# Mean square of the output projection by eight accumulating ones-matmuls instead of a strided sum and one

## The chip, the core and the metric

One NeuronCore of a Trainium2 chip runs the kernel, written in Bass: five engines (TensorE, VectorE, ScalarE, GpSimd, and SyncE, which only issues DMA transfers), each with its own program and held together by semaphores. The metric is the time of one execution on the device in microseconds; lower is better.

## The reference, cut to what matters

The kernel computes one layer of a hybrid decoder on 2048 prompt tokens and 8 sample tokens. After the two groups of heads (gated DeltaNet and dilated attention) their outputs, 1024 channels per token, go through the output projection. What surrounds the change is this part:

```python
def rmsnorm(x, g):
    xf = x.astype(jnp.float32)
    y = xf * lax.rsqrt(jnp.mean(xf * xf, axis=-1, keepdims=True) + RMS_EPS)
    return (y * g.astype(jnp.float32)).astype(x.dtype)
...
    mix = jnp.concatenate([o_dn.reshape(B, S, DN_V), o_at.astype(x.dtype).reshape(B, S, AT_W)], axis=-1) @ w_out
    x = x + rmsnorm(mix, g_post_mix)
    gt, up = jnp.split(rmsnorm(x, g_pre_ffn) @ w_gate_up, 2, axis=-1)
```

So each token needs two mean squares over 1024 channels here: that of the product `mix`, and that of the new `x`.

## The kernel before, in words

The program is a row of stages, one function each, with a barrier of all engines between them: input projection (tiles named `pa_...`), sample DeltaNet (`sd_`), DeltaNet and attention (`pb_`), merge and sample attention (`pm_`, `sa_`), **output projection (`pc_`)**, gate and up (`pd_`), down projection (`pe_`), embedding gate (`pf_`). Activations are held transposed, with channels on the 128 partitions and tokens along the free dimension: a block is `[128, KD=8, TB=412]`, and NB=5 blocks hold the 2048+8 tokens, padded to 2060. A sum over channels is therefore a sum over the 8 tiles of a block and then over the 128 partitions.

`output_projection` (line 1785) works on the five blocks with these programs:

- **SyncE** loads `mix` and `x` blocks and stores the results `x1` and `h2`.
- **GpSimd** makes the low part of each split block, `mix_lo` (line 1882). The block's products start with a wait for it (line 1951).
- **ScalarE** makes `mix_hi` (line 1904), evacuates each of the eight products to `out` (line 1918), squares `out` and later `x` into the one tile `sq` (lines 1920 and 1924), and takes the square roots (lines 1922 and 1926). The split of the block after next comes first in line, between the second root of one block and the evacuations of the following one.
- **TensorE** makes eight products per block (called product 0 to product 7 below), each of 24 matmuls of 128x412 (lines 78 to 80, through `hi_lo_products`; operands are rounded to `float32r` and split in a high and a low part). The two means of block b-1 stand inside block b: `mean(2b-2)` ahead of product 2, `mean(2b-1)` ahead of product 7. Product 7 waits for the evacuation of product 0 of its block (there are seven banks), and product 0 of a block for all eight of the block before. The means of the last block stand behind everything.
- **VectorE** sums the squares over the 8 tiles with a strided reduce (line 1980), takes the reciprocal of the root (line 1982), scales (lines 1988 and 1996, eight instructions each) and adds the residual (line 1993), twice in this form per block.

The mean itself is one `float32` matmul with a 128x128 matrix of 1/1024, which sums over the partitions and leaves the result on all of them:

```python
            def mean(n):
                pe.wait_ge(sums_done, n + 1)
                pe.matmul(mean_ps[:, 0:TB], ones_mean[:, :], ssum[:, :], start=True, stop=True).then_inc(means_done, 1)
```

`ssum` holds first the sums (from VectorE) and then the roots (from ScalarE, line 1922 or 1926).

Of the kernel before, what the change touches and what calls it, by code (L numbers as in the profile page):

```python
# [23 lines left out]
ALU = mybir.AluOpType  # L24
ACT = mybir.ActivationFunctionType
AX_X = mybir.AxisListType.X
# [5 lines left out]
TB = 412  # L32
NB = 5
TOK = NB * TB
KD = D // P
# [13 lines left out]
def allocators(nc, ctx):  # L49

    semaphores = []

    def sbuf(name, shape, dtype):
        return ctx.enter_context(nc.sbuf_tensor(name, shape, dtype))

    def psum(name, shape, dtype):
        return ctx.enter_context(nc.psum_tensor(name, shape, dtype))

    def sem(name):
        semaphores.append(nc.alloc_semaphore(name))  # L60
        return semaphores[-1]

    def clear():
        nc.clear_and_free_semaphores(semaphores)
        nc.all_engine_barrier()

    ctx.callback(clear)
    return sbuf, psum, sem
# [7 lines left out]
def hi_lo_products(pe, out, w_hi, w_lo, a_hi, a_lo, first, last):  # L76
# [1 line left out]
    pe.matmul(out, w_hi, a_hi, start=first, stop=False)  # L78
    pe.matmul(out, w_lo, a_hi, start=False, stop=False)  # L79
    return pe.matmul(out, w_hi, a_lo, start=False, stop=last)  # L80

N_DN, N_Z, N_AT = 12, 4, 12
# [5 lines left out]
def norm_and_input_projection(nc, t):  # L90


    with ExitStack() as ctx:
# [289 lines left out]
        def _(dve):  # L383
# [58 lines left out]
            def attn_tile(c, par, first, parts):  # L442
                if first:
                    dve.wait_ge(z_stored[par], 16 * (N_Z // 2))
                else:
                    dve.wait_ge(at_stored[par], landed(c - A0 - 2, par, 3))
                for b in range(NB):
                    dve.wait_ge(proj_done, c * NB + (b + 1))
                    dve.tensor_copy(raw[par][0:parts, b * TB:(b + 1) * TB],
                                    proj_ps[0:parts, b, 0:TB]).then_inc(evacuated, 1)  # L450
                if parts == P:
                    dve.wait_ge(evacuated, (c - (N_Z - 1)) * NB)
                    dve.tensor_copy(res[par][:, 0:S].rearrange("p (r m) -> p r m", r=4),
                                    raw[par][:, 0:S].rearrange("p (m r) -> p r m", r=4)).then_inc(perm4_done, 1)
# [5 lines left out]
                attn_tile(i, 0, False, P)  # L460
                attn_tile(i + 1, 1, False, P)
            attn_tile(NT, 0, False, 36)

CH = P
# [667 lines left out]
            finish(NC - 1)  # L1134

QB = S // P
FLAT = P * 384

# [632 lines left out]
            act_samples(act)  # L1773

def blocks(engine, step):

    step(0, 0, True)
    with engine.Fori(1, (NB + 1) // 2) as j:  # L1780
        step(2 * j - 1, 1, False)
        step(2 * j, 0, False)


def output_projection(nc, t):


    with ExitStack() as ctx:
        sbuf, psum, sem = allocators(nc, ctx)
# [8 lines left out]
        sq = sbuf("pc_sq", [P, KD, TB], F32)  # L1798
        ssum = sbuf("pc_ssum", [P, TB], F32)
# [3 lines left out]
        ones_mean = sbuf("pc_ones", [P, P], F32)  # L1803
        prod_ps = psum("pc_prod", [P, 7, 512], F32)
        mean_ps = psum("pc_mean", [P, 512], F32)
# [9 lines left out]
        prod_done = sem("pc_prod_done")  # L1815
        bank_read = sem("pc_bank_read")
        squares_done = sem("pc_squares_done")
        sums_done = sem("pc_sums_done")
        means_done = sem("pc_means_done")
        roots_done = sem("pc_roots_done")  # L1820
        recips_done = sem("pc_recips_done")
        scaled_done = sem("pc_scaled_done")
        x1_done = sem("pc_x1_done")
        h2_done = sem("pc_h2_done")
# [71 lines left out]
        @block.scalar  # L1896
        def _(act):
            act.wait_ge(consts_set, 2)

            def split_mix(b, par):  # L1900
                act.wait_ge(mix_loaded, 16 * b + 16)
                if not isinstance(b, int):
                    act.wait_ge(prod_done, b * KD - KD)
                act.activation(mix_hi[:, par], mix[:, :, :], ACT.Copy).then_inc(mix_hi_done, 1)

            def split_w(j, par):
                act.wait_ge(w_loaded[par], landed(j, par))
                act.activation(w_hi[:, bass.ds(j, 1), :], w_raw[:, par:par + 1, :], ACT.Copy).then_inc(w_hi_done, 1)

            split_mix(0, 0)  # L1910
            for_pairs(act, KD, split_w)

            def block_work(b, par):
                if not isinstance(b, int):
                    act.wait_ge(stored[par], landed(b, par, 2) - 32)
                for j in range(KD):
                    act.wait_ge(prod_done, b * KD + (j + 1))
                    act.activation(out[:, par, j, :], prod_ps[:, j % 7, 0:TB], ACT.Copy).then_inc(bank_read, 1)
                act.wait_ge(bank_read, b * KD + KD)
                act.activation(sq[:, :, :], out[:, par], ACT.Square).then_inc(squares_done, 1)  # L1920
                act.wait_ge(means_done, 2 * b + 1)
                act.activation(ssum[:, :], mean_ps[:, 0:TB], ACT.Sqrt, bias=eps[:, 0:1]).then_inc(roots_done, 1)
                act.wait_ge(x1_done, b + 1)
                act.activation(sq[:, :, :], x[:, par], ACT.Square).then_inc(squares_done, 1)
                act.wait_ge(means_done, 2 * b + 2)
                act.activation(ssum[:, :], mean_ps[:, 0:TB], ACT.Sqrt, bias=eps[:, 0:1]).then_inc(roots_done, 1)


            split_mix(1, 1)
            block_work(0, 0)  # L1930
            with act.Fori(1, NB // 2) as j:
                split_mix(2 * j, 0)
                block_work(2 * j - 1, 1)
                split_mix(2 * j + 1, 1)
                block_work(2 * j, 0)
            split_mix(NB - 1, 0)
            act.wait_ge(stored[1], 32)
            block_work(NB - 2, 1)
            act.wait_ge(stored[0], 64)
            block_work(NB - 1, 0)  # L1940

        @block.tensor
        def _(pe):
            pe.wait_ge(consts_set, 2)

            def mean(n):
                pe.wait_ge(sums_done, n + 1)
                pe.matmul(mean_ps[:, 0:TB], ones_mean[:, :], ssum[:, :], start=True, stop=True).then_inc(means_done, 1)

            def block_products(b, par, first):  # L1950
                pe.wait_ge(mix_lo_done, b + 1)
                for j in range(KD):
                    if first:
                        pe.wait_ge(w_lo_done, j + 1)
                    if not first and j == 2:
                        mean(2 * b - 2)
                    if not first and j == 7:
                        mean(2 * b - 1)
                    if j == 7:
                        pe.wait_ge(bank_read, b * KD + 1)  # L1960
                    elif not first:
                        pe.wait_ge(bank_read, b * KD + (j - 7 if j else 0))
                    for k in range(KD):
                        w = slice(k * P, (k + 1) * P)
                        mm = hi_lo_products(pe, prod_ps[:, j % 7, 0:TB], w_hi[:, j, w], w_lo[:, j, w],
                                            mix_hi[:, par, k, :], mix_lo[:, par, k, :], k == 0, k == KD - 1)
                    mm.then_inc(prod_done, 1)

            blocks(pe, block_products)
            mean(2 * NB - 2)  # L1970
            mean(2 * NB - 1)

        @block.vector
        def _(dve):
            dve.wait_ge(gains_loaded, 32)

            def rms(n):

                dve.wait_ge(squares_done, n + 1)
                dve.tensor_reduce(ssum[:, :], sq[:, :, :].rearrange("p k t -> p t k"), AX_X, ALU.add).then_inc(sums_done, 1)  # L1980
                dve.wait_ge(roots_done, n + 1)
                dve.reciprocal(rstd[:, :], ssum[:, :]).then_inc(recips_done, 1)
                dve.wait_ge(recips_done, n + 1)

            def norms(b, par, first):
                rms(2 * b)
                for k in range(KD):
                    m = dve.scalar_tensor_tensor(out[:, par, k, :], out[:, par, k, :], gains[:, 0, k:k + 1],
                                                 rstd[:, :], ALU.mult, ALU.mult)
                m.then_inc(scaled_done, 1)  # L1990
                dve.wait_ge(x_loaded[par], landed(b, par))
                dve.wait_ge(scaled_done, b + 1)
                dve.tensor_tensor(x[:, par], x[:, par], out[:, par], ALU.add).then_inc(x1_done, 1)
                rms(2 * b + 1)
                for k in range(KD):
                    m = dve.scalar_tensor_tensor(out[:, par, k, :], x[:, par, k, :], gains[:, 1, k:k + 1],
                                                 rstd[:, :], ALU.mult, ALU.mult)
                m.then_inc(h2_done, 1)

            blocks(dve, norms)  # L2000

def wait_at_least(engine, semaphore, value):
# [5 lines left out]
def gate_and_up(nc, t, shifted):  # L2010


    with ExitStack() as ctx:
# [117 lines left out]
        def _(dve):  # L2131
# [15 lines left out]
            hidden_tile(0)  # L2147
            with dve.Fori(1, KF) as j:
                hidden_tile(j)

KH = KF // 2
# [2 lines left out]
def down_projection(nc, t):  # L2156


    with ExitStack() as ctx:
# [168 lines left out]
        def _(dve):  # L2328
# [25 lines left out]
                split_a(b + 1)  # L2354
                norm(b)
            norm(NB - 1)

def embedding_gate(nc, t):  # L2360
# [249 lines left out]
            block_work(NB - 1, 0, False)  # L2610

def wait_for_caches(nc, shifted):
    with nc.Block() as block:

# [14 lines left out]
def build(nc, t):  # L2631
    for name, shape in SCRATCH.items():
        t[name] = nc.dram_tensor("scratch_" + name, list(shape), F32, kind="Internal").ap()
    with nc.semaphore("caches_shifted") as shifted:
# [6 lines left out]
        down_projection(nc, t)  # L2641
        embedding_gate(nc, t)
        wait_for_caches(nc, shifted)

def tiles_of(w, k, n):
# [77 lines left out]
```

## Time and profile before

| what | value |
|---|---|
| median of 3 runs | 4524.89 us (4519.2 to 4528.29) |
| span of the profiled execution | 4524.1 us |
| TensorE busy, share of the span | 3799.9 us, 84% |
| VectorE busy | 1573.8 us, 35% |
| ScalarE busy | 1172.7 us, 26% |
| GpSimd busy | 895.9 us, 20% |
| mean granted TensorE clock, share of full speed | 0.907 |

For the profiled execution only its span is given, which agrees with the median to 0.8 us. The output projection occupies some 290 us of it, from about 2279 us to about 2570 us after the start. A whole-kernel share says little about one stage: what counts there is which wait ends last in that stretch. In a row of the timeline the first number is the start in us from the start of the span, the second how long the row took; a number in brackets is how long the engine had been idle before it, with what ended that. A `float32` matmul shows as two records of TensorE; a `float32r` one (the products) as one.

### The profile page before, as it was taken

The page shows a single profiled execution, that of the slowest core. Times are in us where ns is not written, and L with a number is a line of the kernel's source. Part 1 is how long each engine was busy: PE and PEld are TensorE (multiplying, and loading weights), DVE is VectorE, ACT ScalarE, POOL GpSimd, SP SyncE. Part 2 cuts the span into 40 slices and gives each one's busy share as a digit, 9 for nine tenths or more (in the row PEclk, how much of TensorE's full clock was granted, in tenths as well). Part 3 has the DMA queues.
Part 4 walks back from the last instruction along what each step waited for, and adds up shares of the span by engine and source line. Part 5 has one row for each costly group of instructions (what it writes and reads, how often), then busy time and mean ns, then how long its engine had stood idle before and what let it go on. Part 6 is the DMA issues. An engine that isn't in the chain of part 4 may idle for free. (4 is left out here: it accounts for less than half of the span.)

```text
span 4524.1 us, 54467 instructions
## 1 busy us (share of the span) xinstructions
PE 3799.9 (84%) x21730; PEld 3643.9 (81%) x21730; DVE 1573.8 (35%) x1825; ACT 1172.7 (26%) x2054; POOL 895.9 (20%) x422
## 2 busy tenths in 40 slices
PE   2999998278898999995568499999999799998686
PEld 2999998168888888884568399999999798988686
DVE  5543121235555555564518610000000023332443
ACT  3111121044444444452023210101010133332221
POOL 3111111012112121221122011111111044443121
PEclk8999999578998989997679799999999899999798
DMA  2223343541222313215433343421111245553211
GB/s 84 57 61 85 126 163 129 77 113 43 78 64 57 74 47 80 62 52 146 119 127 123 152 139 130 148 93 37 56 37 56 85 159 174 173 173 106 103 70 58
DMA packets 267951, 443.09 MB, mean 98 GB/s; under 512 B 55659, under 2 KB 212139, under 8 KB 251996
## 3 DMA queue, kind: packets, MB, share of 16 engines
q1 hardware_dynamic: 267812, 441.02, 31.4%
q8 instruction: 114, 1.87, 0.2%
q14 instruction: 25, 0.20, 0.0%
HBM read 300.36 MB, written 174.14 MB: 105 GB/s over the span
## 5 line engine op out<-in xcount | busy, mean ns | idle before, releaser
L78 PE MATMUL pd_prod<-pd_h_hi,pd_whi 128*128 128x412 f32 x1760 | 615.3, 350 | 34.7 <-DVE pd_h_lo L2135 34.7
L79 PE MATMUL pd_prod<-pd_h_hi,pd_wlo 128*128 128x412 f32 x1760 | 616.5, 350 | 0.0
L80 PE MATMUL pd_prod<-pd_h_lo,pd_whi 128*128 128x412 f32 x1760 | 616.3, 350 | 0.0
L78 PE MATMUL pa_proj<-pa_h_hi,pa_whi 128*128 128x412 f32 x1160 | 411.2, 354 | 25.3 <-POOL pa_wlo L246 16.8
L79 PE MATMUL pa_proj<-pa_h_hi,pa_wlo 128*128 128x412 f32 x1160 | 411.3, 355 | 0.0
L80 PE MATMUL pa_proj<-pa_h_lo,pa_whi 128*128 128x412 f32 x1160 | 408.7, 352 | 0.0
L2144 DVE TENSOR_TENSOR pd_act<-pd_prod,pd_gate 128x412 f32<-128x412 f32 x110 | 64.5, 587 | 908.4 <-PE pd_prod L80 908.4
L78 PE MATMUL pe_prod<-pe_ahi,pe_whi 128*128 128x412 f32 x880 | 316.4, 359 | 71.3 <-POOL pe_wlo L2248 38.2
L78 PEld LDWEIGHTS pd_prod<-pd_h_hi,pd_whi 128*128 128x128 f32 x1760 | 331.4, 188 | 38.6 <-issue 30.5
L79 PEld LDWEIGHTS pd_prod<-pd_h_hi,pd_wlo 128*128 128x128 f32 x1760 | 331.6, 188 | 2.2
L80 PEld LDWEIGHTS pd_prod<-pd_h_lo,pd_whi 128*128 128x128 f32 x1760 | 331.3, 188 | 1.4
L2248 POOL TENSOR_TENSOR pe_wlo<-pe_w,pe_whi 128x1408 fp32r<-128x1408 f32 x80 | 261.3, 3287 | 307.5 <-ACT pe_whi L2259 307.5
L79 PE MATMUL pe_prod<-pe_ahi,pe_wlo 128*128 128x412 f32 x880 | 314.1, 357 | 0.0
L80 PE MATMUL pe_prod<-pe_alo,pe_whi 128*128 128x412 f32 x880 | 313.6, 356 | 0.0
L2071 POOL TENSOR_TENSOR pd_wlo<-pd_w,pd_whi 128x1024 fp32r<-128x1024 f32 x44 | 108.0, 2455 | 953.2 <-ACT pd_whi L2086 953.2
L78 PEld LDWEIGHTS pa_proj<-pa_h_hi,pa_whi 128*128 128x128 f32 x1160 | 222.0, 191 | 30.9 <-issue 13.7
L78 PEld LDWEIGHTS pe_prod<-pe_ahi,pe_whi 128*128 128x128 f32 x880 | 171.1, 194 | 78.1 <-POOL pe_wlo L2248 43.6
L79 PEld LDWEIGHTS pa_proj<-pa_h_hi,pa_wlo 128*128 128x128 f32 x1160 | 221.7, 191 | 2.1 <-issue 1.0
L80 PEld LDWEIGHTS pa_proj<-pa_h_lo,pa_whi 128*128 128x128 f32 x1160 | 221.6, 191 | 0.9
L864 PE MATMUL pb_ps<-pb_qkv 64*128 64x128 f32 x1280 | 212.2, 307 | 0.0
L864 PEld LDWEIGHTS pb_ps<-pb_qkv 64*128 64x128 f32 x1280 | 173.6, 205 | 30.0 <-issue 18.0
L773 ACT ACTIVATE pb_e<-pb_s,pb_uo 128x256 f32<-128x256 f32 (+1 forms) x384 | 176.6, 462 | 73.6 <-DVE pb_uo L1053 73.6
(342 smaller groups left out, 6799.9 us busy)
## 6 DMA issues: line engine op xcount, KB each, us to landing
pe_w<-in_w_down SPq DMA_DIRECT2D x80, 704.0 KB, 4.2
scratch_at<-pa_work SPq DMA_DIRECT2D x24, 1024.0 KB, 5.7
pb_qkv<-scratch_at SPq DMA_DIRECT2D x32, 768.0 KB, 6.9
scratch_a<-pd_act SPq DMA_DIRECT2D x22, 1030.0 KB, 5.4
pe_a<-scratch_a SPq DMA_DIRECT2D x5, 4532.0 KB, 21.3
pd_w<-in_w_gate_up SPq DMA_DIRECT2D x44, 512.0 KB, 5.8
out_new_cache_k<-in_cache_k SPq DMA_DIRECT2D x8, 2046.0 KB, 11.6
out_new_cache_v<-in_cache_v SPq DMA_DIRECT2D x8, 2046.0 KB, 17.0
```

The costliest lines, as they stand in the source:

```text
L78: pe.matmul(out, w_hi, a_hi, start=first, stop=False)
L79: pe.matmul(out, w_lo, a_hi, start=False, stop=False)
L80: return pe.matmul(out, w_hi, a_lo, start=False, stop=last)
L773: m = act.activation(keys_seen(e[:, j % 2, :], j)[:, n, :], keys_seen(s[:, j % 2, :], j)[:, n, :], ACT.Exp, bias=uo[v][:, nm:nm + 1], accu ...
L864: m = pe.matmul(col(bank(SCORES + j % 2), 2 * n + half), qkv[v][rows, par, tile * P:(tile + 1) * P], qkv[v][rows, unit, (4 + tile) * P:(5 ...
L2071: pool.tensor_tensor(w_lo[:, par, :], w_raw[:, par, :], w_hi[:, par, :].bitcast(F32), ALU.subtract).then_inc(w_lo_done, 1)
L2144: dve.tensor_tensor(act_row[:, cols], prod_ps[:, b, 0:TB], gate[:, cols], ALU.mult).then_inc(acts_done, 1)
L2248: pool.tensor_tensor(w_lo[:, q, :], w_raw[:, q % 2, :], w_hi[:, q, :].bitcast(F32), ALU.subtract).then_inc(w_lo_done, 1)
```

## The change

In the output projection alone, `mean(n)` now waits for the squares themselves and takes eight `float32` matmuls over the eight tiles of `sq`, accumulated in the same bank. The strided sum on VectorE and its semaphore `sums_done` go. Two waits are added: ScalarE's first root of a block (from the second block on) waits for the reciprocal before, since the ordering through `sums_done` is gone, and VectorE waits for the last scaling of the block before ahead of its first reciprocal. The other norms of the kernel keep the strided sum.

```diff
@@ output_projection, scalar @@
                 act.activation(sq[:, :, :], out[:, par], ACT.Square).then_inc(squares_done, 1)
                 act.wait_ge(means_done, 2 * b + 1)
+                if not isinstance(b, int) or b:
+                    act.wait_ge(recips_done, 2 * b)
                 act.activation(ssum[:, :], mean_ps[:, 0:TB], ACT.Sqrt, bias=eps[:, 0:1]).then_inc(roots_done, 1)
@@ output_projection, tensor @@
             def mean(n):
-                pe.wait_ge(sums_done, n + 1)
-                pe.matmul(mean_ps[:, 0:TB], ones_mean[:, :], ssum[:, :], start=True, stop=True).then_inc(means_done, 1)
+                pe.wait_ge(squares_done, n + 1)
+                for k in range(KD):
+                    mm = pe.matmul(mean_ps[:, 0:TB], ones_mean[:, :], sq[:, k, :], start=k == 0, stop=k == KD - 1)
+                mm.then_inc(means_done, 1)
@@ output_projection, vector @@
             def rms(n):
 
-                dve.wait_ge(squares_done, n + 1)
-                dve.tensor_reduce(ssum[:, :], sq[:, :, :].rearrange("p k t -> p t k"), AX_X, ALU.add).then_inc(sums_done, 1)
                 dve.wait_ge(roots_done, n + 1)
                 dve.reciprocal(rstd[:, :], ssum[:, :]).then_inc(recips_done, 1)
                 dve.wait_ge(recips_done, n + 1)
 
             def norms(b, par, first):
+                if not first:
+                    dve.wait_ge(h2_done, b)
                 rms(2 * b)
```

What this makes of the order of TensorE's instructions, around the second mean of a block (between product 6, whose last three matmuls come first, and product 7). Before:

```order
L78 MATMUL pc_prod<-pc_mixhi,pc_whi 128x412
L79 MATMUL pc_prod<-pc_mixhi,pc_wlo 128x412
L80 MATMUL pc_prod<-pc_mixlo,pc_whi 128x412
L1948 MATMUL pc_mean<-pc_ssum,pc_ones 128x412
L1960 REGISTER_ALU
L78 MATMUL pc_prod<-pc_mixhi,pc_whi 128x412
```

One matmul stands between the two products. The same place on TensorE after the change (its lines are numbered one or two lower there):

```order
L78 MATMUL pc_prod<-pc_mixhi,pc_whi 128x412
L79 MATMUL pc_prod<-pc_mixhi,pc_wlo 128x412
L80 MATMUL pc_prod<-pc_mixlo,pc_whi 128x412
L1946 MATMUL pc_mean<-pc_sq,pc_ones 128x412 x8
L1959 REGISTER_ALU
L78 MATMUL pc_prod<-pc_mixhi,pc_whi 128x412
```

It is eight now, and nothing else has moved; the first mean, ahead of product 2, changes alike, and the two at the stage's end become sixteen matmuls.

On VectorE, the work of one block in the loop (the first norm, the addition, the second norm), before:

```order
L1980 TENSOR_REDUCE pc_ssum<-pc_sq 128x412
L1982 RECIPROCAL pc_rstd<-pc_ssum 128x412
L1988 SCALAR_TENSOR_TENSOR pc_out<-pc_out,pc_gains,pc_rstd 128x412 x8
L1991 ISA
L1993 TENSOR_TENSOR pc_x<-pc_x,pc_out 128x3296
L1979 REGISTER_ALU
L1980 TENSOR_REDUCE pc_ssum<-pc_sq 128x412
L1982 RECIPROCAL pc_rstd<-pc_ssum 128x412
L1996 SCALAR_TENSOR_TENSOR pc_out<-pc_x,pc_gains,pc_rstd 128x412 x8
```

Two reduces stand in it. VectorE's work of one block after the change:

```order
L1979 RECIPROCAL pc_rstd<-pc_ssum 128x412
L1987 SCALAR_TENSOR_TENSOR pc_out<-pc_out,pc_gains,pc_rstd 128x412 x8
L1990 ISA
L1992 TENSOR_TENSOR pc_x<-pc_x,pc_out 128x3296
L1978 REGISTER_ALU
L1979 RECIPROCAL pc_rstd<-pc_ssum 128x412
L1995 SCALAR_TENSOR_TENSOR pc_out<-pc_x,pc_gains,pc_rstd 128x412 x8
```

Both reduces are gone and the rest keeps its order.

## Rows read from the trace of the kernel before

**Rows 1.** The page: the span.

```profile
span 4524.1 us, 54467 instructions
```

**Rows 2.** Groups of instructions, 2336 to 2570 us: count | busy us, mean ns | idle before.

```profile
L1980 DVE TENSOR_REDUCE pc_ssum<-pc_sq 128x412 f32<-128x3296 f32 x10 | 65.4, 6543 | 91.0 <-ACT pc_sq L1920 75.9 <-ACT pc_sq L1924 15.1
...
L1948 PE MATMUL pc_mean<-pc_ssum,pc_ones 128*128 128x412 f32 x20 | 10.6, 617 | 32.9 <-DVE pc_ssum L1980 32.9
```

**Rows 3.** Waits, 2280 to 2570 us: total us, times, longest us.

```profile
ACT pc_ssum L1926 <- PE pc_mean L1948: 42.2, 5, 8.6
```

**Rows 4.** Timeline of TensorE: first products and means of the blocks.

```profile
2347.03 0.45 PE L78 MATMUL pc_prod<-pc_mixhi,pc_whi 128*128 128x412 f32 x1 [2.17 <-POOL pc_mixlo L1882]
...
2356.12 0.85 PE L1948 MATMUL pc_mean<-pc_ssum,pc_ones 128*128 128x412 f32 x2
...
2379.27 0.85 PE L1948 MATMUL pc_mean<-pc_ssum,pc_ones 128*128 128x412 f32 x2
...
2384.06 0.71 PE L78 MATMUL pc_prod<-pc_mixhi,pc_whi 128*128 128x412 f32 x1 [3.94 <-ACT pc_out L1918]
...
2391.45 0.45 PE L78 MATMUL pc_prod<-pc_mixhi,pc_whi 128*128 128x412 f32 x1 [1.10 <-POOL pc_mixlo L1882]
...
2401.71 0.96 PE L1948 MATMUL pc_mean<-pc_ssum,pc_ones 128*128 128x412 f32 x2 [0.97 <-DVE pc_ssum L1980]
...
2482.98 0.45 PE L78 MATMUL pc_prod<-pc_mixhi,pc_whi 128*128 128x412 f32 x1 [1.07 <-POOL pc_mixlo L1882]
...
2516.59 0.85 PE L1948 MATMUL pc_mean<-pc_ssum,pc_ones 128*128 128x412 f32 x2
2518.55 0.45 PE L78 MATMUL pc_prod<-pc_mixhi,pc_whi 128*128 128x412 f32 x1 [1.10 <-ACT pc_out L1918]
```

**Rows 5.** Timeline of ScalarE: around block 1's product 7, and the last evacuation.

```profile
2380.16 0.60 ACT L1926 ACTIVATE pc_ssum<-pc_mean,pc_eps 128x412 f32<-128x412 f32 x1 [8.50 <-PE pc_mean L1948]
2380.66 2.94 ACT L1904 ACTIVATE pc_mixhi<-pc_mix 128x3296 fp32r<-128x3296 f32 x1
...
2390.39 0.51 ACT L1918 ACTIVATE pc_out<-pc_prod 128x412 f32<-128x412 f32 x1 [3.96 <-PE pc_prod L80]
2390.94 2.96 ACT L1920 ACTIVATE pc_sq<-pc_out 128x3296 f32<-128x3296 f32 x1
...
2414.39 2.96 ACT L1924 ACTIVATE pc_sq<-pc_x 128x3296 f32<-128x3296 f32 x1 [11.08 <-DVE pc_x L1993]
...
2523.37 0.51 ACT L1918 ACTIVATE pc_out<-pc_prod 128x412 f32<-128x412 f32 x1 [2.44 <-PE pc_prod L80]
```

**Rows 6.** Timeline of GpSimd, the split of block 2.

```profile
2383.68 7.64 POOL L1882 TENSOR_TENSOR pc_mixlo<-pc_mix,pc_mixhi 128x3296 fp32r<-128x3296 f32 x1 [36.79 <-ACT pc_mixhi L1904]
```

**Rows 7.** Timeline of VectorE: end of one block's work, start of the next.

```profile
2383.56 11.56 DVE L1996 SCALAR_TENSOR_TENSOR pc_out<-pc_x,pc_gains,pc_rstd 128x412 f32<-128x412 f32 x8
2395.04 6.61 DVE L1980 TENSOR_REDUCE pc_ssum<-pc_sq 128x412 f32<-128x3296 f32 x1
```

**Rows 8.** Timeline of TensorE's weight loads: eight ones-matmuls of 512 columns, line 1492.

```profile
2088.63 0.33 PEld L1492 LDWEIGHTS pm_ps<-sa_diag,sa_ones 128*128 128x128 f32 x1 [0.52 <-issue]
...
2093.42 0.19 PEld L1492 LDWEIGHTS pm_ps<-sa_diag,sa_ones 128*128 128x128 f32 x1 [0.24 <-issue]
```

**Rows 9.** Their matmuls as one row of TensorE's timeline.

```profile
2086.79 8.94 PE L1492 MATMUL pm_ps<-sa_diag,sa_ones 128*128 128x512 f32 x16 [24.30 <-DVE sa_diag L1530]
```

**Rows 10.** Windows; the column behind POOL is the granted clock, 1.00 at full speed.

```profile
2086.70:2090.00 3.30, 3.21 (x4) 1.50 (x5) 0.68 (x5) 0.60 (x1) 0.00 (x0) 0.50 1.06 260
2090.00:2095.50 5.50, 5.50 (x13) 2.17 (x11) 0.77 (x6) 3.58 (x6) 0.00 (x0) 0.96 1.06 279
...
2384.00:2391.00 7.00, 6.30 (x24) 5.84 (x24) 7.00 (x2) 3.01 (x9) 7.00 (x1) 0.76 0.00 0
...
2391.40:2401.70 10.30, 9.28 (x48) 8.90 (x48) 10.26 (x8) 2.50 (x1) 0.00 (x0) 1.00 0.46 177
```

**Rows 11.** Timeline of ScalarE: the two roots of the last block.

```profile
2534.76 0.60 ACT L1922 ACTIVATE pc_ssum<-pc_mean,pc_eps 128x412 f32<-128x412 f32 x1 [7.89 <-PE pc_mean L1948]
...
2557.22 0.60 ACT L1926 ACTIVATE pc_ssum<-pc_mean,pc_eps 128x412 f32<-128x412 f32 x1 [7.89 <-PE pc_mean L1948]
```

More of the change, by code:

```diff
@@ L1817, in output_projection @@
         squares_done = sem("pc_squares_done")
-        sums_done = sem("pc_sums_done")
         means_done = sem("pc_means_done")
```

## The prediction

> **What bounds the stage now.** I read the span first [rows 1], then the groups of instructions of the stage [rows 2], to see what is taken out: ten strided sums of 6.54 us on VectorE, 65.4 us in all, that end 32.9 us of TensorE's waiting. That is the most this change could be hoped to give. It is no measure of what it gives, so I read the waits next [rows 3]: ScalarE's second root waits for TensorE's mean, 42.2 us in five times. The timelines say why [rows 4 to 7].
>
> In block 1 the first product starts at 2347.03, the first mean at 2356.12 and the second at 2379.27 [rows 4]. Neither has an idle time before it: when TensorE got there, VectorE's sum lay ready. In block 2 the first mean (2401.71) did wait, 0.97 us. The rest of TensorE's waiting for sums is at the stage's end, where nothing is left to multiply. What a block always waits for comes after the second mean: root (2380.16), `mix_hi` of the next block (2380.66, 2.94 us) [rows 5], `mix_lo` on GpSimd (2383.68, 7.64 us) [rows 6], and with its end the next block's first product at 2391.45, released by `mix_lo` [rows 4]. From the second mean's start to that product it is 12.18 us. Product 7 goes on beside this, behind a wait of 3.94 us for an evacuation. So a block is one loop over TensorE, ScalarE and GpSimd, and through both means. VectorE has a loop of its own, slow because its last scalings take 11.56 us beside GpSimd's work; they end at 2395.04, the sum runs to 2401.65, and that is the wait of 0.97 us [rows 4, 7].
>
> **What the change removes.** On VectorE 10 x 6.54 us. Inside blocks 1 to 4 this buys only the waits ahead of the first mean, about a microsecond each in three blocks. In the tail it buys two sums of 6 us outright, since each root there comes 7.89 us after the squares [rows 11].
>
> **What it adds.** Seven more `float32` matmuls per mean. The nearest rows are very near: eight matmuls on a ones matrix in a row, two records each, at 512 columns [rows 8, 9]. At full clock the loads follow each other by 0.19 + 0.24 = 0.43 us, at half clock by 0.33 + 0.52 = 0.85 us. Scaled by 412/512 that is 0.345 and 0.685 us a record, so 0.69 us a matmul at full clock and **5.5 us a mean** (16 records), 4.8 us more than now; at half clock 11.0 us. That those were not accumulated is the one difference; I see no reason for accumulation to cost, since the products accumulate over 24 matmuls. The lower end is one pass, as a product's matmul has: 48 of them fill 9.09 us, 0.19 us each, 1.5 us a mean. The upper end is 11.0 us. I take 5.5, the row of the same operation.
>
> The Trainium skill has a rule that would make them cheaper (TensorE: Matmul & The Clock Gate, Back-to-back issue gap): in a real stream of loads and matmuls of 512 columns it measured about 131 ns each, because they overlap. With the four passes of true `float32` (FP8 and Floating Point Precision) that would be an estimate of 32 x 131 x 412/512 = 3.4 us a mean, and about 21 us less in the sum below. The trace disagrees: 0.43 us for each half of such a matmul.
>
> **The sum, block by block.** In the loop of blocks 1 to 3 everything keeps its length but the two means:
>
> - first product to first mean: 9.09 us as in block 1, now without a wait. The squares are there: they end 2.96 us after the last evacuation [rows 5], well inside two products.
> - first mean to second: 2379.27 - 2356.12 = 23.15, plus 4.8 = 27.95. The second squares must be ready by then. The first root starts 0.2 us behind the mean's 5.5, and the squares end 0.60 + 11.08 + 2.96 = 14.6 us after it starts [rows 5], 20.3 us after the mean's start and 7.6 us before the second mean asks for them.
> - second mean to next block: 12.18 + 4.8 = 17.0.
>
> Together 54.05 us. Three blocks: 162.2 against 2482.98 - 2347.03 = 135.95, so **+26.2 us**. Block 4 has no split behind its mean: from its first product to the last evacuation 2523.37 - 2482.98 = 40.39 now [rows 4, 5], then 9.09 + 27.95 + (2523.37 - 2516.59) + 4.8 = 48.6, **+8.2 us**. The removed waits are inside these figures.
>
> **The tail.** TensorE starts each of the last two means after idling. After 24.3 us of idling the eight matmuls of line 1492 ran the first 3.3 us at clock 0.50 and the next 5.5 at 0.96 [rows 9, 10]. With five of sixteen records slow a mean takes 5 x 0.685 + 11 x 0.345 = 7.2 us, plus some 0.25 to start and to release: 7.45 against 7.89. Both: **-0.9 us**. Bounds: all fast, 5.7, gives -4.4 for both; all slow, 11.4, gives +7.0.
>
> The two added waits cost nothing: the reciprocal and the scalings they ask for end long before. VectorE's scalings keep running beside GpSimd's `mix_lo`, as both start from the same root. The DMA loads and stores all move with the block, which is longer than before, so none comes closer to being late. Sum: 26.2 + 8.2 - 0.9 = +33.5 us on 4524.1, so 4557.6; the median stands 0.8 above that execution: **4558 us, 0.7% slower**.
>
> **Rivals.** The whole forecast can be put as one line: with a mean of m us at full clock the change gives 10m - 25 us beyond the tail's clock. (Blocks 3 x (43.05 + 2m) + 37.6 + 2m, and a tail of 2m + 0.4, against 135.95 + 40.39 + 15.8.) It breaks even at m = 2.5.
>
> *Faster: one pass.* If each ones-matmul streams its 412 columns once, m = 1.5, and the waits and the tail outweigh it: -10 us, 4515. For it: a product's matmul does. Against it: each mean shows two records and `float32` operands, and line 1492 shows 0.43 us a record. 4%.
>
> *No change: the records overlap down to the weight load.* In a long accumulation the spacing falls from 0.345 to 0.19 us, what a load takes at full clock [rows 8]. Then m = 3.0, +5 us, 4530. Against: eight in a row did not do so. 4%. The rule of the Trainium skill above (TensorE: Matmul & The Clock Gate, Back-to-back issue gap) describes such an overlap.
>
> *Much slower: the clock.* Product 7 runs behind 3.94 us of idling, at clock 0.76 over its stretch, while the products after it are at 1.00 [rows 4, 10]. The wait stays. If the low level then lasts as long again, into the next block, it costs half of some 7 us per block, 3.5 each, +14 over four blocks, and the tail's means may be all slow: 4572 to 4580. 14%. The Trainium skill warns against idle gaps between bursts of matmuls, as they drop the clock to half (TensorE: Matmul & The Clock Gate, Why this matters for your kernels). By that rule the trace agrees for product 7, and the granted clock shows the recovery right behind it.
>
> *VectorE as the bound* (busy nearly all through a block, so its 13 us per block would come off): TensorE's own work answers it. Eight products of 4.5 us and two means of 5.5 are 47 us, more than the 45.3 us of a block now, even with nothing to wait for. I give that no chance of its own.
>
> **The numbers.** The forecast has 78%. Its own range comes from the tail's bounds (-3.5 to +8 around it), from product 7 taking up to 7.2 us and then setting the next block's start (+0.5 a block), and from the runs' spread of 4.5 us to either side. Taken to the nearer part of the clock's case: 4547 to 4575. About 0.2%, 9 us, is what a measurement of this kernel can tell from no change. Faster 4%, within it 4%, slower 92%.
>
> **What would show it.** In the changed profile the means' TensorE records are 160, with starts 0.34 us apart inside a block. First product to first mean stays near 9.1 us with no wait for VectorE; the two means lie 28 us apart; the second mean's start and the next block's first product 17 us, released by `mix_lo`; blocks are 54 us apart. VectorE is idle for over 20 us of each block. The tail's roots come some 7.5 us after the squares. The forecast is wrong if records lie closer than 0.3 us, if the products after product 7 stay slow, or if a mean waits for the squares.

## The result, and the profile after

| | before | after |
|---|---|---|
| median | 4524.36 us (4519.2 to 4528.29, 4 runs) | 4560.81 us (4556.48 to 4571.92, 4 runs) |
| ratio | | 1.0081, 95% interval 1.0064 to 1.0098 |
| span of the profiled execution | 4524.1 us | 4570.1 us |
| VectorE busy | 1573.8 us | 1508.8 us |
| TensorE busy | 3799.9 us | 3866.5 us |

The change costs 36.5 us by the medians, 0.8%; 4558 us was predicted. VectorE lost its 65 us and the kernel got slower by more than half of that.

The groups of instructions of the stage after the change, 2336 to 2610 us (count | busy us, mean ns | idle before), for [rows 2]:

```profile
L1946 PE MATMUL pc_mean<-pc_sq,pc_ones 128*128 128x412 f32 x160 | 61.3, 539 | 18.2 <-ACT pc_sq L1921 14.7 <-ACT pc_sq L1915 3.6
...
L1979 DVE RECIPROCAL pc_rstd<-pc_ssum 128x412 f32<-128x412 f32 x10 | 27.3, 2728 | 214.4 <-ACT pc_ssum L1919 134.2 <-ACT pc_ssum L1923 80.2
```

160 records stand where 20 stood. The 18.2 us of TensorE's idling ahead of the means all lie in the tail, ahead of the last two (3.6 and 14.7). VectorE now idles in front of each reciprocal until the root is there.

TensorE's timeline from block 1 to block 2, for [rows 4]: first product, second mean, product 7, first product of block 2, its first mean.

```profile
2353.39 0.45 PE L78 MATMUL pc_prod<-pc_mixhi,pc_whi 128*128 128x412 f32 x1 [2.17 <-POOL pc_mixlo L1877]
...
2362.48 0.85 PE L1946 MATMUL pc_mean<-pc_sq,pc_ones 128*128 128x412 f32 x2
...
2390.49 5.69 PE L1946 MATMUL pc_mean<-pc_sq,pc_ones 128*128 128x412 f32 x16
...
2400.12 0.71 PE L78 MATMUL pc_prod<-pc_mixhi,pc_whi 128*128 128x412 f32 x1 [3.94 <-ACT pc_out L1913]
...
2408.24 0.45 PE L78 MATMUL pc_prod<-pc_mixhi,pc_whi 128*128 128x412 f32 x1 [0.60 <-ACT pc_out L1913]
...
2417.38 0.85 PE L1946 MATMUL pc_mean<-pc_sq,pc_ones 128*128 128x412 f32 x2
```

(The rows of the two first means show only the first two of their sixteen records, since the views end there.) From first product to first mean 9.09 us, to the second mean 28.01, to the next block 17.75, where the prediction had 9.09, 27.95 and 17.0. The first mean of block 2 no longer waits. One reading differs: the next block is released by the last evacuation (line 1913) and not by `mix_lo`. The windows say why, with the granted clock behind the POOL column:

```profile
2400.00:2407.70 7.70, 7.52 (x24) 6.98 (x24) 7.70 (x2) 2.52 (x8) 7.39 (x1) 0.60 0.00 0
2408.30:2423.00 14.70, 14.70 (x65) 12.16 (x66) 2.89 (x6) 2.89 (x1) 0.00 (x0) 1.00 0.65 246
```

Product 7, the 24 matmuls of the first row, stood at clock 0.60, where the same product had 0.76 before [rows 10]. It took 7.5 us instead of 6.3 and ended later than `mix_lo`. In blocks 2 and 3 it was alike: 7.4 and 7.3 us at clock 0.61 and 0.62.

ScalarE's two last roots, for [rows 11]:

```profile
2577.62 0.60 ACT L1919 ACTIVATE pc_ssum<-pc_mean,pc_eps 128x412 f32<-128x412 f32 x1 [7.53 <-PE pc_mean L1946]
...
2600.61 0.60 ACT L1923 ACTIVATE pc_ssum<-pc_mean,pc_eps 128x412 f32<-128x412 f32 x1 [8.42 <-PE pc_mean L1946]
```

7.53 and 8.42 us after the squares against 7.89 twice: the tail (from the last evacuation to the last root) gives nothing.

**Where the 37 us are.** Blocks 1 to 3, from first product to first product: 2517.75 - 2353.39 = 164.4 against 135.95, +28.4. The last block, to its last evacuation: 2566.59 - 2517.75 = 48.8 against 40.4, +8.4. Tail +0.2. The profiled execution was the slowest of its four; of its 46 us, 6.4 lie ahead of block 0's last evacuation (2351.26 against 2344.90) and 2.6 behind its last root, in stages whose code is the same.

For that reason I compare all kernels below in two ways: by the ratio to the runs of before on the same chip, and by a **stage time**, read from ScalarE's rows of the profiled execution: from the start of block 0's last evacuation to the start of the last root. Before it is 2557.22 - 2344.90 = 212.3 us, after 2600.61 - 2351.26 = 249.4, +37.0. The ratio is an estimate from all the runs and need not be the quotient of the two medians. The stage time comes from one execution of each kernel. It also holds the wait ahead of block 1's first product, 2.2 us in most of them and 0.6 to 0.7 in four (sums kept, the two waits, eight for the first mean, and the last kernel of the table), which lies ahead of anything that these edits move; so I read nothing from differences of 2 us or less.

### The profile page after: what moved, and what is told of

It reads as the page before. It is cut to its first block and busy times, and to the rows that moved or that the text cites. A ratio compares the mean times of both kernels' runs of the same rounds, so it can differ in the third digit from the quotient of the medians.

```text
span 4570.1 us, 54743 instructions
## 1 busy us (share of the span) xinstructions
PE 3866.5 (85%) x21870; PEld 3688.6 (81%) x21870; DVE 1508.8 (33%) x1815; ACT 1173.3 (26%) x2054; POOL 896.7 (20%) x422
## 5 line engine op out<-in xcount | busy, mean ns | idle before, releaser
L78 PE MATMUL pa_proj<-pa_h_hi,pa_whi 128*128 128x412 f32 x1160 | 411.6, 355 | 21.6 <-POOL pa_wlo L245 14.1
L862 PEld LDWEIGHTS pb_ps<-pb_qkv 64*128 64x128 f32 x1280 | 174.8, 206 | 30.5 <-issue 18.5
L887 PEld LDWEIGHTS pb_ps<-pb_vtok,pb_eT 128*128 128x128 f32 x1280 | 173.5, 206 | 28.3 <-issue 10.3
```

Source lines behind the costliest of these rows:

```text
L862: m = pe.matmul(col(bank(SCORES + j % 2), 2 * n + half), qkv[v][rows, par, tile * P:(tile + 1) * P], qkv[v][rows, unit, (4 + tile) * P:(5 ...
L887: m = pe.matmul(bank(OUTPUT)[:, hh], col(eT[:, j % 2, :], 2 * n + half), vtok[v][:, unit, hh], start=j // 4 == 2 or half == 0, stop=half == 1)
```

## The experiments

All kernels, with the longest stage time first; the third column is the stage time's difference to before's 212.3 us:

| kernel | stage time | difference | ratio to before, 95% interval |
|---|---|---|---|
| sixteen matmuls a mean | 304.3 | +92.0 | 1.0186 (1.0164 to 1.0208) |
| **changed kernel** | 249.4 | +37.0 | 1.0081 (1.0064 to 1.0098) |
| sums kept, unread | 247.1 | +34.7 | 1.0065 (1.0043 to 1.0087) |
| second mean earlier | 237.6 | +25.3 | 1.0070 (1.0054 to 1.0085) |
| eight for second mean alone | 234.0 | +21.7 | 1.0047 (1.0032 to 1.0063) |
| split earlier | 233.2 | +20.9 | 1.0042 (1.0026 to 1.0057) |
| eight for first mean alone | 226.4 | +14.1 | 1.0040 (1.0024 to 1.0055) |
| **before** | 212.3 | | 1 |
| before, with the two waits | 212.0 | -0.3 | 1.0003 (0.9988 to 1.0017) |
| float32r means | 205.4 | -7.0 | 0.9986 (0.9974 to 0.9999) |
| before, split earlier | 196.0 | -16.3 | 0.9958 (0.9943 to 0.9974) |
| float32r, second mean earlier | 194.0 | -18.3 | 0.9963 (0.9949 to 0.9977) |
| float32r, second mean and split earlier | 183.0 | -29.4 | 0.9927 (0.9913 to 0.9940) |

The first theory was that of the prediction: a block is one loop over TensorE, ScalarE and GpSimd that runs through both means, so the price is the matmuls' own time. Its rivals were that the two new waits cost something, or that VectorE's load matters.

### Twice the matmuls

```diff
-            pool.memset(ones_mean[:, :], 1.0 / D).then_inc(consts_set, 1)
+            pool.memset(ones_mean[:, :], 0.5 / D).then_inc(consts_set, 1)
...
-                for k in range(KD):
-                    mm = pe.matmul(mean_ps[:, 0:TB], ones_mean[:, :], sq[:, k, :], start=k == 0, stop=k == KD - 1)
+                for k in range(2 * KD):
+                    mm = pe.matmul(mean_ps[:, 0:TB], ones_mean[:, :], sq[:, k % KD, :], start=k == 0, stop=k == 2 * KD - 1)
```

> The changed kernel with every mean taken by sixteen float32 ones-matmuls (the eight squares twice, the matrix halved). Theory (the means stand in one loop over TensorE, ScalarE and GpSimd, at 0.69 us a matmul): 8 x 0.69 = 5.5 us more for each of ten means, +55 us on the changed kernel's 4561, so 4616 us, blocks 5.5 + 5.5 us longer (65 to 66 us). Rival (the loss comes from the two added waits or from VectorE's new order, the matmuls hide in waiting): within 5 us of 4561.

Measured: 4616.37 us, ratio 1.0186. The stage is 304.3 - 249.4 = 54.9 us longer than the changed kernel's, the 55 that were expected. Blocks, from last evacuation to last evacuation on ScalarE:

```profile
2409.96 0.51 ACT L1913 ACTIVATE pc_out<-pc_prod 128x412 f32<-128x412 f32 x1 [3.79 <-PE pc_prod L80]
...
2476.59 0.51 ACT L1913 ACTIVATE pc_out<-pc_prod 128x412 f32<-128x412 f32 x1 [5.10 <-PE pc_prod L80]
```

That is 66.6 us for block 2; block 1 took 66.1 and block 3 65.4. The runs of before on this chip were slower (median 4533.68) than those beside the changed kernel (4524.36), so against its own before this kernel loses only some 84 us by the ratio, where the stage says 92; that gap stays open. Within the stage nothing hides a matmul of a mean: the eight means up to the last evacuation cost 43.3 us more and the two of the tail 11.7, so all ten cost their full time.

### The same number of matmuls in one pass

```diff
-        sq = sbuf("pc_sq", [P, KD, TB], F32)
+        sq = sbuf("pc_sq", [P, KD, TB], F32R)
...
-        ones_mean = sbuf("pc_ones", [P, P], F32)
+        ones_mean = sbuf("pc_ones", [P, P], F32R)
...
-            pool.memset(ones_mean[:, :], 1.0 / D).then_inc(consts_set, 1)
+            pool.memset(ones_mean[:, :].bitcast(F32), 1.0 / D).then_inc(consts_set, 1)
```

> The changed kernel with the squares and the ones matrix as float32r, one pass a matmul instead of two records (the squares are rounded to float32r before they are summed). Theory: 0.19 us a matmul as in the products, 1.5 us a mean instead of 5.5: 4.0 us less for each of eight means in the loop, and some 9 us less in the tail: 4561 - 32 - 9 = 4520 us, 4 us below the kernel before. Blocks of 46 us. Rival (the price lies in the number of matmuls or in waits and not in the passes): within 5 us of 4561.

Measured: 4523.38 us beside before's 4533.68, ratio 0.9986 (its interval ends at 0.9999): the loss is gone, and perhaps a little more. Groups of TensorE, 2336 to 2560 us:

```profile
L1946 PE MATMUL pc_mean<-pc_sq,pc_ones 128*128 128x412 f32 x80 | 19.0, 385 | 18.2 <-ACT pc_sq L1921 14.7 <-ACT pc_sq L1915 3.6
```

80 records for 80 matmuls, and a mean of eight fills 1.66 us at full clock. The number of matmuls is the changed kernel's, so it is the two records of 0.34 us of each `float32` matmul that cost, against one of 0.19 us here. The stage is 249.4 - 205.4 = 44.0 us shorter than the changed kernel's, for 41 expected. This and the sixteen matmuls bracket the forecast's line (10m - 25 us): m = 1.5 gave -7, 5.5 gave +37, 11 gave +92, so 11.0 and 10.0 us for each us of m.

Where the gain on before comes from matters for what follows. The last two roots, with their waits behind the squares:

```profile
2537.02 0.60 ACT L1919 ACTIVATE pc_ssum<-pc_mean,pc_eps 128x412 f32<-128x412 f32 x1 [2.66 <-PE pc_mean L1946]
...
2554.78 0.60 ACT L1923 ACTIVATE pc_ssum<-pc_mean,pc_eps 128x412 f32<-128x412 f32 x1 [3.20 <-PE pc_mean L1946]
```

2.66 and 3.20 us, against 7.89 twice before [rows 11]: the tail is 9.9 us shorter (23.9 for 33.9). From block 0's last evacuation to the last block's the kernel took 181.4 us, 2.9 more than before's 178.5, in blocks of 46.2 us for 45.3. So inside the loop eight `float32r` matmuls still cost more than VectorE's sum and one matmul. Only the tail, where that sum stood in the chain, gained.

### VectorE's sums kept beside it

```diff
             def rms(n):
 
+                dve.wait_ge(squares_done, n + 1)
+                dve.tensor_reduce(spare[:, :], sq[:, :, :].rearrange("p k t -> p t k"), AX_X, ALU.add).then_inc(sums_done, 1)
                 dve.wait_ge(roots_done, n + 1)
```

and, on ScalarE, a wait for `sums_done` ahead of each square.

> The changed kernel with the ten strided sums put back on VectorE, into a spare tile that nobody reads; each reciprocal stands behind its sum, and ScalarE overwrites the squares only behind it. Theory (VectorE is not in the loop, and each sum ends before the mean beside it): no change, 4561 within 5 us. Rival (taking 65 us of sums off VectorE gives something back and hides part of the loss): 5 to 40 us slower than the changed kernel.

Measured: 4564.71 us, ratio 1.0065; the stage is 2.3 us shorter than the changed kernel's, 1.6 of it in the wait ahead of block 1's first product. VectorE, 2336 to 2610 us:

```profile
L1984 DVE TENSOR_REDUCE pc_spare<-pc_sq 128x412 f32<-128x3296 f32 x10 | 65.6, 6562 | 91.9 <-ACT pc_sq L1919 76.4 <-ACT pc_sq L1926 15.1
...
L1986 DVE RECIPROCAL pc_rstd<-pc_ssum 128x412 f32<-128x412 f32 x10 | 27.3, 2728 | 56.3 <-ACT pc_ssum L1928 32.3 <-ACT pc_ssum L1923 24.0
```

All ten sums are back, 65.6 us, and VectorE still idles 56.3 us ahead of its reciprocals. In this loop 65 us of work more or less on VectorE change nothing. (This doesn't measure the waits ahead of the first means in the kernel before, which are gone here too.)

### The two waits alone, in the kernel before

```diff
                 act.wait_ge(means_done, 2 * b + 1)
+                if not isinstance(b, int) or b:
+                    act.wait_ge(recips_done, 2 * b)
...
+                if not first:
+                    dve.wait_ge(h2_done, b)
                 rms(2 * b)
```

> The kernel before with only the two added waits (ScalarE's first root behind the reciprocal before, VectorE's first norm behind the last scaling of the block before). Theory: both are long over, 4524 us within 4. Rival (the waits carry part of the loss): 5 us or more slower than before.

Measured: 4534.5 us beside 4533.68 for before on the same chip, ratio 1.0003 (0.9988 to 1.0017), and a stage time of 212.0 us. No cost of the waits shows.

### One mean at a time

In each kernel one of the two means of a block is taken by eight matmuls and the other as before:

```diff
-            def mean(n):
+            def mean(n, b, odd):
+                if odd == 0:
                     pe.wait_ge(squares_done, n + 1)
...
+                else:
+                    pe.wait_ge(sums_done, b + 1)
+                    pe.matmul(mean_ps[:, 0:TB], ones_mean[:, :], ssum[:, :], start=True, stop=True).then_inc(means_done, 1)
```

(`odd == 1` in the second), with the reduce on VectorE only for the norms that use it.

> Eight matmuls for the first mean of each block alone; the second keeps the strided sum and one matmul. Theory: block = 9.1 + 27.95 + 12.4 = 49.4 us; three blocks +12.3, the last block +3.4, the tail -0.4: +15 us on before, 4540 us. Rival (VectorE's loop sets the block, so the earlier start of this norm is worth its 6.6 us): 4524 or below.

> Eight matmuls for the second mean of each block alone; the first keeps the strided sum. Theory: block = 9.1 + 0.5 of waiting + 23.15 + 17.75 = 50.5 us; three blocks +15, the last +4, the tail +0.5: +19.5 us on before, 4544 us. It is some 4 us more than for the first mean, since the wait ahead of the first mean stays and product 7 runs slow. Rival as for the first mean: 4524 or below.

Measured: 4542.96 and 4547.28 us beside 4524.51 for before, +18.5 and +22.8 us; by the stage +14.1 and +21.7, which sum to 35.8 of the 37.0 (the medians sum to 41.3, for 36.5). Each mean costs about its half, the second more, as expected. TensorE of the second kernel:

```profile
2411.70 0.96 PE L1952 MATMUL pc_mean<-pc_ssum,pc_ones 128*128 128x412 f32 x2 [1.12 <-DVE pc_ssum L1984]
```

With the sum kept for the first mean its wait stays (1.12 us here, 0.9 to 1.15 in blocks 2 to 4), which eight matmuls there save. Neither came near VectorE's rival, 4524 or below.

### The second mean one product earlier

```diff
-                    if not first and j == 7:
+                    if not first and j == 6:
                         mean(2 * b - 1)
```

> The changed kernel with the second mean moved ahead of product 6 instead of product 7, so that root, split and first evacuation run beside a product. Theory: TensorE no longer idles 3.9 us ahead of product 7, which stays at full clock; second mean to next block 17.05 us, released by mix_lo, first mean to second 23.45: block 49.6 us instead of 54.8; last block 47.1 instead of 48.8; about -17 us on the changed kernel, 4544 us. If only the clock of product 7 mattered it would be -3 us. If the squares are late for the earlier place, TensorE waits there for ScalarE.

Measured: 4557.32 us, 13 us above what was expected. The stage gained 11.8 us of the 17. The window of block 2's first two products (the granted clock behind the POOL column):

```profile
2405.00:2415.60 10.60, 10.60 (x48) 10.46 (x49) 3.62 (x7) 1.12 (x1) 0.00 (x0) 0.84 0.50 181
```

and ahead of it on TensorE:

```profile
2404.96 0.45 PE L78 MATMUL pc_prod<-pc_mixhi,pc_whi 128*128 128x412 f32 x1 [2.37 <-POOL pc_mixlo L1877]
```

Product 7 no longer waits, but the block's end now waits 2.37 us for `mix_lo`, and the clock falls there: the first two products took 10.66 us (to the mean at 2415.62) instead of 9.09, and the clock was back at 1.00 from there. My expectation had the wait and not the clock. That is 1.6 us in each of blocks 2, 3 and 4, 5 of the 13. The other 8 lie outside the stage, in code that doesn't differ: block 0's last evacuation came at 2353.14 in the profiled execution, 8.2 us after before's. They are discussed at the end.

### float32r and the earlier mean

Both edits together.

> float32r squares and ones matrix, and the second mean ahead of product 6. Theory: block = 9.1 + (1.5 + 17.95) + 13.05 = 41.6 us against 45.3 before, three blocks -11, last block -1.4, tail -9.4: -22 us on before, 4502 us, faster than both kernels. Rival (VectorE's scalings of 11.6 us beside GpSimd, or the squares, are late next): a block of 43 us or more, 4508 or above.

Measured: 4507.43 us beside 4524.51, ratio 0.9963: faster than both kernels. Blocks 1 and 2 took 43.1 and 43.2 us, block 3 the expected 41.6. `mix_lo` was waited for by 2.2 to 2.4 us each time, but the first two products took 10.6 us at clock 0.84 in blocks 1 and 2 and 9.1 us at 1.00 in blocks 3 and 4; so the wait alone doesn't decide on the clock, and what does the runs don't tell. Two blocks of 43 us are also what the rival said, but not for its reason: no mean inside the loop waited for the squares. What the loop still waits for behind the second mean is ScalarE's and GpSimd's split, so the next edit went there.

### The split ahead of the second root

ScalarE idles while it waits for the second mean; the split of the block after next needs nothing of it.

```diff
                 act.activation(sq[:, :, :], x[:, par], ACT.Square).then_inc(squares_done, 1)
+                if more:
+                    split_mix(b + 2, par)
                 act.wait_ge(means_done, 2 * b + 2)
...
-            with act.Fori(1, NB // 2) as j:
-                split_mix(2 * j, 0)
-                block_work(2 * j - 1, 1)
-                split_mix(2 * j + 1, 1)
-                block_work(2 * j, 0)
-            split_mix(NB - 1, 0)
+            block_work(1, 1, True)
+            act.wait_ge(stored[0], 32)
+            block_work(2, 0, True)
```

Made to the changed kernel, to the kernel before, and to the `float32r` kernel with the earlier mean:

> The changed kernel with ScalarE's split of the block after next moved from behind the second root to ahead of it, into the time in which ScalarE waits for the second mean (the loop on ScalarE written out). Theory (root, split, mix_lo and the slow product 7 stand in the loop behind the second mean): second mean to next block 12.0 us instead of 17.2 to 17.7, released by the last evacuation; blocks of 49.1 us instead of 54.8, -17 us on the changed kernel, 4544 us. Rival (TensorE's own work sets the block, at 47 us of means and products, or squares and VectorE are next): blocks above 52 us, 4552 or more.

> The same move in the kernel before, strided sums and single ones-matmul kept. Theory: second mean to next block 7.4 us instead of 12.2, blocks of 39.6 us instead of 45.3, as GpSimd's work no longer lies beside VectorE's scalings: -17 us on before, 4507 us. Rival (VectorE's 42 us of work per block sets the pace next): blocks of 43 us or more, 4517 or above.

> float32r squares and ones matrix, second mean ahead of product 6, and the split ahead of the second root. Theory: TensorE no longer waits 2.4 us for mix_lo between blocks and its clock stays up: blocks of 39.7 us instead of 43, -10 us on the kernel without the last move, 4497 us, 27 us below before. If the tail alone made the earlier gain, no change from 4507.

Measured, beside 4535.5 us for before on the same chip: 4551.78, 4511.66 and 4502.9 us, ratios 1.0042, 0.9958 and 0.9927. By the stage the move is worth 249.4 - 233.2 = 16.2 us, 212.3 - 196.0 = 16.3 us and 194.0 - 183.0 = 11.0 us; 17, 17 and 10 were expected (1.5 of the 11.0 lie in the wait ahead of block 1's first product). Blocks 1 to 3 took 49.3, 40.1 and 39.9 us on average (49.1, 39.6 and 39.7 expected), and none reached its rival's mark. Writing out ScalarE's loop was not measured apart from the move, but the wait that the move was to shorten did shorten. In the changed kernel with the split moved, product 7's wait and window are:

```profile
2400.58 0.45 PE L78 MATMUL pc_prod<-pc_mixhi,pc_whi 128*128 128x412 f32 x1 [1.10 <-ACT pc_out L1913]
```

```profile
2400.60:2405.10 4.50, 4.50 (x24) 4.39 (x24) 4.46 (x5) 2.36 (x6) 0.00 (x0) 1.00 0.00 0
```

1.10 us instead of 3.94, and full clock. In the kernel before with the move, VectorE shows a second part of the gain:

```profile
2377.61 4.56 DVE L1995 SCALAR_TENSOR_TENSOR pc_out<-pc_x,pc_gains,pc_rstd 128x412 f32<-128x412 f32 x8
```

The last scalings take 4.56 us instead of 11.56 [rows 7], as GpSimd's `mix_lo` now ran from 2368.63 to 2375.90 and was over. Its sums still end 0.4 us late for the first means of blocks 2 to 4, and blocks 2 and 3 took 40.4 and 40.3 us where block 1 took 39.6. The last kernel fills TensorE, block 1 to the last block (window of 155 us, PE busy first):

```profile
2355.00:2510.00 155.00, 152.68 (x809) 150.97 (x810) 74.48 (x70) 51.55 (x51) 22.36 (x4) 1.00 0.37 142
```

The clock stands at 1.00 throughout. It is the fastest of all, 0.73% below before. Against the kernel before with the same move alone it gains 13.1 us of stage time, 10.6 of them in the tail (23.2 us for 33.9); up to the last evacuation, `float32r` means and the earlier place together give 2.5 us, 1.5 of them in that wait ahead of block 1.

## Why the prediction was right, and where it was off

- **What bounds the stage.** The loop over TensorE, ScalarE and GpSimd through both means held: doubling the matmuls cost 54.9 us for 55, keeping the sums or adding the waits alone nothing that the stage time can tell. VectorE as the bound fell too, from both sides: sums added to the changed kernel, and sums taken out of the kernel before one at a time.
- **The price of a mean.** 5.5 us taken from line 1492, 5.69 us for the row of sixteen records with the last one's end. Accumulation costs nothing. The two rivals of cheaper matmuls fell with it. The sentence on the sustained rate in the Trainium skill (TensorE: Matmul & The Clock Gate, Back-to-back issue gap) did not carry over; eight in a row, accumulated or (scaled to 412 columns) not, went at 0.34 us a record. One pass, m = 1.5, gave -7.0 us by the stage, where the line had -10.
- **The sum.** Blocks 1 to 3: +28.4 for +26.2. The last block: +8.4 for +8.2. The waits ahead of the first means went, as stated.
- **Second mean to next block: the term that was mis-sized.** 17.75 us measured for 17.0. I let `mix_lo` release the block and named product 7 at 7.2 us only for the range (+0.5 a block). It took 7.3 to 7.5 us, at a clock of 0.60 to 0.62, and set the start of all three blocks: +2.2 us. Its last evacuation released block 2 in the kernel before as well (0.60 us ahead of 2437.66), so one case of it was there to be read. Why the low stretch reached over all of product 7 each time, where it reached over part of it in two of three blocks before, the runs don't tell; with sixteen matmuls a mean it did so in two of three blocks, in the `float32r` kernel in one.
- **The tail.** +0.2 us for -0.9. The first mean matched (7.53 for 7.45). The second took 8.42 us, since eight of its sixteen records ran at the low clock and not five:

```profile
2592.20:2597.30 5.10, 5.06 (x8) 2.62 (x9) 0.00 (x0) 0.00 (x0) 0.00 (x0) 0.50 0.30 127
2597.40:2600.60 3.20, 3.17 (x10) 1.41 (x8) 0.00 (x0) 0.00 (x0) 0.00 (x0) 1.00 0.00 0
```

- **The size.** By the medians the forecast is 2.8 us off, by the stage 3.5 (+37.0 for +33.5). Medians here can't tell some 8 us apart, so their closer agreement is in part luck; the stage's parts carry the claim. The lower end of the range, 4547, goes 3 us below what its own terms give (4558 - 3.5 - 4.5 = 4550).
- **The clock as a rival.** It did not spread into the next block (1.00 from 2408.3 on), so its +14 us did not come. But in a milder form, a slow stretch over all of product 7, it made 2.2 us of the miss, and in the kernels with the earlier mean it cost what I had not counted.

**Still open.** By the medians the kernel with the earlier mean lost 32.8 us, by its stage 25.3; for the sixteen matmuls it is 84 by the ratio and 92 by the stage. The other way round, the kernel before with the split moved gained 16.3 us by the stage and 19 by the ratio. The part of the profiled execution ahead of the stage, the same code in all thirteen kernels, ended between 2338.95 and 2359.28 us (block 0's last evacuation), and runs of the same kernel on one chip spread over 7 to 27 us. I can't tell whether a kernel has its own level there or one execution only its luck. It is why differences below some 8 us are read from the stage here and not from the medians.

## What to carry to other kernels

Before work moves from an engine that looks busy to one that looks idle in places, ask which engine's instructions the blocks' loop runs through: here VectorE was busy 112 of 136 us in blocks 1 to 3 of the kernel before, and taking its sums away still gave the loop only the waits ahead of three first means, 2.6 us in all, while each us added to a mean cost 10 us, one for each of the ten means. A reduction by ones-matmuls costs far less where each matmul shows one record (1.66 us for eight, in `float32r`) and not two slow ones (5.7 us). Even so it paid only where the strided sum stood in the chain, in the tail with nothing left to multiply; in the loop of the `float32r` kernel it cost 2.9 us. The kernel that this points to, before with the split moved and `float32r` means in the tail alone, was not run. What stood behind the second mean and needed nothing of it, a split of 3 us with 7.6 us of GpSimd behind it, was worth 16 us once it was moved ahead of the wait, in the kernel before as well.

## What the runs showed of the hardware

- TensorE's clock behind short waits: behind 1.10 us ahead of product 7 (split moved) it stood at 1.00. Behind 3.94 us ahead of product 7 (before, and after the change) the product had 0.60 to 0.76. Behind 2.2 to 2.4 us ahead of a block's first product it went both ways: 1.00 in block 1 of the kernel before (2.17 us) and in blocks 3 and 4 of the `float32r` kernel with the earlier mean (2.31 and 2.37 us), 0.84 in its block 2 and in block 2 of the kernel with the earlier mean (2.37 us both). At a clock of 0.60 the 24 matmuls of a product took 7.5 us instead of 4.5.
- Eight scalings of VectorE, each with two full operands, took 11.6 us beside GpSimd's subtraction and 4.56 us without it; GpSimd's took 7.6 instead of 7.3 us. The Trainium skill states such a contention over the SBUF interfaces that the two engines share, for VectorE instructions with two SBUF inputs (GPSIMD Engine Reference, Specifications), and the trace agrees; what this case adds is that an order on ScalarE decides whether it happens.
